# Sums of squares for the background RMS norms: four column groups of TensorE and two adding products instead of eight full-width products

### Which function is being tuned?

```python
def rmsnorm(x, g):
    xf = x.astype(jnp.float32)
    r = lax.rsqrt(jnp.mean(xf * xf, axis=-1, keepdims=True) + RMS_EPS)
    return (xf * r).astype(x.dtype) * g
...
y_p = macaron_half_ffn(y_p, *ffn1)                       # norm 0 inside
q, k, v, u = split_projection(rmsnorm(y_p, mix_norm[i]), w_in[i])   # norm 1
attn = swa_prompt(q, k, v, rel_bias, sinks[i])
ssm, s_re, s_im = s5_block(u, x0, *ssm_w)
y_p = y_p + jnp.concatenate([attn, ssm], axis=-1) @ w_out[i]
y_p = macaron_half_ffn(y_p, *ffn2)                       # norm 2 inside
...
y_prompt = rmsnorm(y_p, final_norm)                      # norm 3
```

### What does the change do?

A norm may now be `split` into two steps, `mp` and `ms`, with a slot of the stream between them. In `mp`, chunk kc is multiplied by 32 columns of the matrix of equal numbers and lands in the 32 PSUM partitions of column group kc mod 4, so that four partial sums stand in the four groups. ScalarE copies them into bf16, VectorE subtracts that copy from PSUM and keeps the rest in bf16 too, and in `ms` two full-width products add the two halves over all 128 partitions; ln gets a scale of 32. The two norms at the start and the last one (128 columns) stay whole; the other 18 are split.

```diff
     def norm_now(self, gi, ti, bank):
-        for _ in self.norm_fin(gi, ti, bank):
+        for _ in self.norm_fin(gi, ti, bank, split=False):
             pass
...
+        if split:
+            self.add('mp', gi, ti, bank, o, n, rb, self.bank[bank], self.rt[rb])
+            self.bank[bank] = [(S.ln, (gi, ti, o))]
+            yield None
+        self.add('ms', gi, ti, bank, o, n, rb, self.bank[bank], self.rt[rb], split)
...
-            fin = Stream(self.final_tile(ti, 4 + k % 2, o, n), 1.0)
+            fin = Stream(self.final_tile(ti, 4 + k % 2, o, n, k < 3), 1.0)
...
@@ the input projection @@
             next(g)
             gs.append(g)
         yield None
+        for g in gs:
+            next(g)
+        yield None
         for _ in gs[0]:
             yield 2.0
...
@@ the end of the output projection @@
             g = self.norm_fin(2, ti, 6 + i % 2)
             next(g)
+            if i == 2:
+                yield None
+                next(g)
             gens.append(g)
+            if i == 1:
+                yield None
+                for g in gens:
+                    next(g)
         yield None
-        for g in gens:
+        for g in gens[-2:] if len(tiles) == 2 else gens[1:]:
             yield from g
...
@@ TensorE @@
+            if kind == 'mp':
                 gi, ti, bank, o, n, rb, had, _ = a
+                en.wait_ge(S.const, 'eps')
+                en.after(had)
+                for kc in range(KC):
+                    g = 32 * (kc % 4)
+                    en.wait_ge(*sqtok(S, gi, kc, ti, o))
+                    mm = e.matmul(ps[bank][g:g + 32, :n], m.ones[:, 0:32], m.hs(kc, ti)[:, o:o + n], start=kc < 4, stop=kc >= 4,
+                                  skip_group_check=True)
+                mm.then_inc(*S.mp((gi, ti, o)))
+
+            elif kind == 'ms' and a[-1]:
+                gi, ti, bank, o, n, rb, _, _, _ = a
+                hl = m.rt[rb].bitcast(BF16)
+                en.wait_ge(S.mhi, (gi, ti, o))
+                en.wait_ge(S.mlo, (gi, ti, o))
+                e.matmul(ps[bank][:, :n], m.ones[:], hl[:, 0:n], start=True, stop=False)
+                e.matmul(ps[bank][:, :n], m.ones[:], hl[:, 512:512 + n], start=False, stop=True).then_inc(*S.ms((gi, ti, o)))
...
@@ ScalarE @@
+            elif kind == 'mp':
+                gi, ti, bank, o, n, rb, _, rt_had = a
+                en.wait_ge(S.mp, (gi, ti, o))
+                en.after(rt_had)
+                e.activation(out=m.rt[rb].bitcast(BF16)[:, 0:n], in_=ps[bank][:, :n], func=AF.Copy).then_inc(*S.mhi((gi, ti, o)))
...
-                e.activation(out=rt[:, :n], in_=ps[bank][:, :n], func=AF.Ln, bias=m.epst[:, 0:1], scale=1.0).then_inc(*S.ln((gi, ti, o)))
+                e.activation(out=rt[:, :n], in_=ps[bank][:, :n], func=AF.Ln, bias=m.epst[:, 0:1], scale=32.0 if split else 1.0).then_inc(*S.ln((gi, ti, o)))
...
@@ VectorE @@
+            elif kind == 'mp':
+                gi, ti, bank, o, n, rb, _, _ = a
+                hl = m.rt[rb].bitcast(BF16)
+                en.wait_ge(S.mhi, (gi, ti, o))
+                e.tensor_tensor(out=hl[:, 512:512 + n], in0=ps[bank][:, :n], in1=hl[:, 0:n], op=sub).then_inc(*S.mlo((gi, ti, o)))
```

More of the change, by code:

```diff
@@ L56 @@
 class Signals:
-    ENGINE = ('const', 'sqa', 'sqd', 'ms', 'ln', 'rstd', 'row', 'gate', 'up', 'silu', 'prod', 'down', 'res',
+    ENGINE = ('const', 'sqa', 'sqd', 'mp', 'mhi', 'mlo', 'ms', 'ln', 'rstd', 'row', 'gate', 'up', 'silu', 'prod', 'down', 'res',
               'proj', 'uev', 'qev', 'kev', 'vproj', 'vev', 'kvo', 'score', 'pexp', 'pv', 'den', 'lnd', 'rden', 'attn',
@@ L67, in __init__ @@
         self.dmas = {}
-        (self.const, self.sqa, self.sqd, self.ms, self.ln, self.rstd, self.row, self.gate, self.up, self.silu, self.prod,
+        (self.const, self.sqa, self.sqd, self.mp, self.mhi, self.mlo, self.ms, self.ln, self.rstd, self.row, self.gate, self.up, self.silu, self.prod,
          self.down, self.res, self.proj, self.uev, self.qev, self.kev, self.vproj, self.vev, self.kvo, self.score,
@@ L461, in norm_now, with norm_fin @@
     def norm_now(self, gi, ti, bank):
-        for _ in self.norm_fin(gi, ti, bank):
+        for _ in self.norm_fin(gi, ti, bank, split=False):
             pass
-    def norm_fin(self, gi, ti, bank, o=0, n=None):
+    def norm_fin(self, gi, ti, bank, o=0, n=None, split=True):
         S = self.S
@@ L468, in norm_fin @@
         rb = (ti + (o > 0)) % 2
-        self.add('ms', gi, ti, bank, o, n, rb, self.bank[bank], self.rt[rb])
+        if split:
[3 more added lines that the diff above has]
+        self.add('ms', gi, ti, bank, o, n, rb, self.bank[bank], self.rt[rb], split)
         self.bank[bank] = [(S.ln, (gi, ti, o))]
@@ L488, in final_gen, with final_tile @@
             yield from self.final_tile(ti, 6 + i % 2)
-    def final_tile(self, ti, bank, o=0, n=None):
+    def final_tile(self, ti, bank, o=0, n=None, split=True):
         n = TT[ti][1] if n is None else n
         kc = 0
-        for c in self.norm_fin(3, ti, bank, o, n):
+        for c in self.norm_fin(3, ti, bank, o, n, split):
             if c is not None:
@@ L1107, in tensor @@
             kind, a = step[0], step[1:]
-            if kind == 'ms':
+            if kind == 'mp':
                 gi, ti, bank, o, n, rb, had, _ = a
+                en.wait_ge(S.const, 'eps')
[13 more added lines that the diff above has]
+                e.matmul(ps[bank][:, :n], m.ones[:], hl[:, 512:512 + n], start=False, stop=True).then_inc(*S.ms((gi, ti, o)))
+            elif kind == 'ms':
+                gi, ti, bank, o, n, rb, had, _, _ = a
                 en.wait_ge(S.const, 'eps')
@@ L1384, in scalar @@
                 e.activation(out=m.hs(kc, ti)[:, o:o + n], in_=m.xs(kc, ti, o, n), func=AF.Square).then_inc(*S.sqa((gi, kc, ti, o)))
+            elif kind == 'mp':
[3 more added lines that the diff above has]
+                e.activation(out=m.rt[rb].bitcast(BF16)[:, 0:n], in_=ps[bank][:, :n], func=AF.Copy).then_inc(*S.mhi((gi, ti, o)))
             elif kind == 'ms':
-                gi, ti, bank, o, n, rb, _, rt_had = a
+                gi, ti, bank, o, n, rb, _, rt_had, split = a
                 rt = m.rt[rb]
```

### What did one profiled run look like?

The page is one execution under the profiler, slowest core; times in us unless marked ns, Lnnn a source line. Parts: engine busy times, 40 slices in busy tenths (PEclk is TensorE's granted clock), DMA queues, the critical chain, the costliest instruction groups (busy, mean ns, idle before and its releaser), DMA issues.

```text
span 1301.9 us, 21868 instructions; the slowest of 8 cores (1291.9 to 1301.9 us)
## 1 busy us (share of the span) xinstructions
PE 1230.4 (95%) x7774; PEld 664.6 (51%) x7774; DVE 668.4 (51%) x1357; ACT 394.3 (30%) x686; POOL 127.1 (10%) x210
## 2 busy tenths in 40 slices
PE   4998999999999899999999799999989998999998
PEld 1443444445664466655556343344445555666666
DVE  3467755561586368643542185578724561222226
ACT  3435211642224422233432114431234441101123
POOL 1112110020000000011200000000011000110000
PEclk9999999999999999999999899999989998999999
DMA  9769743483543244354572253344354268564323
GB/s 192 158 115 225 136 71 66 79 102 38 102 86 65 34 82 89 68 78 66 76 83 44 56 105 52 63 84 87 76 88 82 33 156 150 87 110 80 65 34 138
DMA packets 62264, 117.35 MB, mean 90 GB/s; under 512 B 24072, under 2 KB 30632, under 8 KB 61872
## 3 DMA queue, kind: packets, MB, share of 16 engines
q0 software_dynamic: 43632, 80.79, 40.4%
q1 hardware_dynamic: 18528, 35.18, 9.2%
HBM read 183.39 MB, written 15.37 MB: 153 GB/s over the span
## 4 chain that ended last, share of the span: by engine, by line
PE 80%; DVE 7%; DMA 5%; issue 4%; ACT 4%; DVEq 0%; SPq 0%; ACTq 0%; POOLq 0%
PE ps L1133 42%; PE ps L1145 20%; PE ps L1157 2%; DMA wf<-wgu 2%; PE ps L1345 2%; PE psy L1345 2%; PE psy L1157 2%; DVE hA_s L1574 1%; PE ps L1218 1%; DMA xT_s<-xT 1%; DMA wf<-wd 1%; PE ps L1180 1%; DVE hB_s L1574 1%; PE psy L1198 1%; PE psy L1236 1%
## 5 line engine op out<-in xcount | busy, mean ns | idle before, releaser
L1133 PE MATMUL ps<-hB_s,wf 128*128 128x384 bf16 (+1 forms) x2112 | 331.5, 318 | 7.9 <-DMA wf<-wgu 4.8
L1133 PE MATMUL ps<-hA_s,wf 128*128 128x512 bf16 x1376 | 309.5, 386 | 9.2 <-issue 4.6
L1145 PE MATMUL ps<-aT_s,wf 128*128 128x512 bf16 (+4 forms) x1628 | 304.5, 343 | 3.7 <-DMA wf<-wd 2.6
L1583 DVE TENSOR_TENSOR aT_s<-ps,sg_s 128x512 bf16<-128x512 f32 (+2 forms) x220 | 130.3, 595 | 294.9 <-PE ps L1133 260.2
L1133 PEld LDWEIGHTS ps<-hB_s,wf 128*128 128x128 bf16 x2112 | 206.4, 98 | 130.0 <-issue 14.1
L1400 ACT ACTIVATE sg_s<-ps 128x512 f32<-128x512 f32 (+2 forms) x220 | 114.1, 522 | 480.5 <-PE ps L1133 472.5
L1145 PEld LDWEIGHTS ps<-aT_s,wf 128*128 128x128 bf16 x1628 | 155.0, 98 | 144.2 <-issue 20.0
L1133 PEld LDWEIGHTS ps<-hA_s,wf 128*128 128x128 bf16 x1376 | 135.2, 99 | 176.9 <-issue 24.6
L1591 DVE SCALAR_TENSOR_TENSOR xT_s<-ps,xT_s 128x512 f32<-128x512 f32 (+4 forms) x168 | 95.8, 573 | 173.6 <-PE ps L1145 173.4
L2054 POOL DMA_DIRECT2D wf<-wgu x87 | 46.6, 536 | 679.4 <-PE ps L1133 530.2
L1384 ACT ACTIVATE hB_s<-xT_s 128x384 bf16<-128x384 f32 (+3 forms) x104 | 47.5, 476 | 69.7 <-DVE xT_s L1591 46.5
(11 more groups left out here) (251 smaller groups left out, 983.7 us busy)
## 6 DMA issues: line engine op xcount, KB each, us to landing
wf<-wgu POOLq DMA_DIRECT2D x87, 512.0 KB, 6.2
wf<-wd POOLq DMA_DIRECT2D x59, 352.0 KB, 5.1
scr_tab<-hB_s SPq DMA_DIRECT2D x8, 512.0 KB, 5.4
hA_s<-scr_tab SPq DMA_DIRECT2D x16, 256.0 KB, 4.1
hB_s<-scr_tab SPq DMA_DIRECT2D x16, 256.0 KB, 4.6
yT<-xT_s SPq DMA_DIRECT2D x8, 512.0 KB, 6.8
xT_s<-xT SPq DMA_DIRECT2D x4, 768.0 KB, 7.1
wm_s<-wout POOLq DMA_DIRECT2D x12, 256.0 KB, 4.2
```

What stands on the lines that cost most here:

```text
L1133: mm = e.matmul(ps[b][:, :n], w4[:, u, kc, :], m.hs(kc, ti), start=kc == 0, stop=kc == KC - 1)
L1145: mm = e.matmul(ps[b][:, :n], w3[:, jj, :], m.as_(jj, ti)[:, o:o + n], start=jj == 0, stop=jj == NJH - 1)
L1583: e.tensor_tensor(out=m.as_(jj, ti), in0=ps[UP_BANK[s]][:, :n], in1=m.sg[s % 2][:, :n], op=mul).then_inc(*S.prod(key))
```

### How long did it take before?

| | |
|---|---|
| time, median of 3 | 1301.0 us |
| profiled execution, its own time | 1303.7 us |
| span of its slowest core | 1301.9 us |
| spans of all cores | 1291.9 to 1301.9 us |
| mean granted TensorE clock, by core | 0.986 to 0.991 |
| busy share PE, DVE, ACT, POOL | 95%, 51%, 30%, 10% |

### What did the forecast say?

TensorE was taken to bound the kernel where the change acts. From 1301 us, 10 saved on columns, 2 lost to switching form and 4 to waits gave 1297 us, range 1289 to 1306, with 0.95 for within 2%.

### Faster or slower?

The kernel now needs 2.1% more time.

The change makes the kernel slower: 1326.3 us (1325.0 to 1327.5) against 1299.4 us (1298.1 to 1301.0), ratio 1.0206, 95% interval [1.0186, 1.0226]. That is about 27 us, 24 to 29 by the interval. Some executions fall in a slower state (one of the kernel before took 1431.9 us), and all times and ratios here are of the fast ones alone. The profiled execution's span is 1325.5 us on its slowest core.

The account below looks back on a forecast made before the run.

Parts of the forecast that it names:

- the 8 us (10 less 2) of the forecast: Over 7296 columns of 18 norms, cheaper TensorE products save about 10 us; starting and ending the narrow form takes back 2.
- TensorE bounds the kernel there: Where background norms are woven between feed-forward products, TensorE holds 80% of the chain that ended last; unstreamed columns save time.
- The narrow products run abreast, at about three times the rate: In split norms, 32-column products on four column groups overlap: eight cost 0.43 us instead of 1.30 for 384 columns.
- 0.1 us a norm goes into the change of form: On TensorE, starting and ending the narrow form costs some 0.1 us per split norm, 2 us in all, by estimate.
- The 38 ns a product: Existing 32-column products in the kernel before: 112 of 256 columns take 4.2 us, against 126 ns per full-width one.
- The rival that the forecast named, no overlap: Narrow products streaming 384 or 512 columns do not overlap: 6 us more, 1313 us in all; no separate chance given.
- The two adding products cost 0.33 us for 384 columns: In each split norm, two full-width products add the partial sums, 0.33 us, leaving 0.54 us saved for 384 columns.
- Waits at the hand-overs and the tail: 4 us, 1 to 2 us at each: TensorE soon needs normalised rows at two hand-overs ending the mixed stages and the tail; longer norm chains lose 4 us.
- VectorE and ScalarE have room on average: Per split norm, an added ScalarE copy and VectorE subtraction, near 0.6 us each at 512 columns, fit on both engines.
- The chain of a norm grows by one slot: Each split norm's chain lengthens by over a microsecond and one slot, hurting where TensorE soon needs the rows.

### Why the forecast of 1297 us was wrong

**Main cause of the 27 us.** The split puts a copy on ScalarE and a subtraction on VectorE between two TensorE steps of a norm, and TensorE waits for them where the background stream that holds the norm has no slots left at the end of a stage. That is so for five of the six norms 0 and 2 of half B. With these six summed whole again, and all other norms still split, the kernel went from 1.0206 to 1.0109 of the time before, 12.6 us; with the state-space stream's pace restored first, the same edit was worth 14.7 us. In the trace these waits are 1.72 and 5.38 us at the hand-over from half A to half B in the first block (that stage went from 42.5 to 49.3 us, and back to 42.5 when they were whole) and 1.07 and 5.79 us at the hand-over in the second, with 1.64 us for ScalarE between them (0.80 before).

**Second cause.** The slot that the split adds to half B's input projection delays its state-space stream by one slot. The stream may not go on past its fourth chain while a down stage runs, and with the delay that chain ends just after the down stage has begun, so the stream stands for a whole stage. Restoring only that stream's pace won 6.8 us with the six norms split and 8.8 us with them whole (1.0109 to 1.0041); adding only an empty slot to the kernel before cost 5.7 us (4 to 8). The wait of 15 us that appears in the trace is not its price: in the kernel with the empty slot alone, two earlier stages got 17 us shorter because work had left them.

**The rest** is 5.3 us with both undone and 12 norms still split: 2.2 us stay with only the four norms 2 and 3 of half A split (one of them still waits 3.6 us for its subtraction, though products stand between its steps), so about 3.1 us go with the eight norms of the input projections and the tail, and with the stream's changed pace. How these 3.1 us divide was not tried; TensorE waits 3.2 and 3.8 us for subtractions in the two input projections there, with no product between the two steps of those norms, and in the profiled executions the last stage is 48.4 us instead of 46.0. The stages of the profiled executions add up to only about 2 us over before, where the one of the kernel before was a long one (1303.7 us), so some of the 5.3 us is not located.

**What became of the saving.** It was there. In the profiled executions TensorE was busy for 1230.4 us before and 1229.3 after, but more of the second was at half clock. With the busy time weighted by the granted clock, TensorE's work fell from 1216.6 to 1208.4 us, 8.2 us, against the 8 us (10 less 2) of the forecast. Idle time grew by 24.7 us, and 7.1 us more were lost to the lower clock; the three together are the 23.6 us by which the span grew. These are sums over one profiled core of each kernel, so estimates. With the six norms whole and the stream's pace restored, the same sums (median over the cores) give 6.1 us less work than before, 4.2 us more idle time and 4.7 us more lost to the clock: the saving of the 12 norms was eaten by these two.

Point by point:

- *TensorE bounds the kernel there, so a column saved is time off the end, as long as no new wait is put in its place.* The saving came as forecast; the condition failed. TensorE bounds the kernel on average (95% busy) and not where these norms lie: they lie at hand-overs, where the next product needs the norm's rows. Even where the two steps had other products between them and 1.6 us were saved on TensorE (3.45 to 1.84 us for two norms of 512 columns), the next stage began by waiting 1.94 us for rows from VectorE, and the stage took 79.1 us instead of 78.8.
- *The narrow products run abreast, at about three times the rate, and 0.1 us a norm goes into the change of form.* Right: 16 of 512 columns, two norms, took 0.98 us against 3.45 us for 16 full ones, 3.5 times; a quarter of 3.45 us is 0.86, so the change of form cost about 0.1 us for the two. (The 38 ns a product that the forecast read from the kernel before is a little high: its 4.2 us also hold 16 products of the same form from another buffer, which makes it 33 ns.) The Trainium skill, page "TensorEngine Tiling (Array Packing)", section "Theoretical Speedup", gives up to 4 times for 32 columns; the trace agrees. The rival that the forecast named, no overlap, is refuted by the same measurement.
- *The two adding products cost 0.33 us for 384 columns.* Right at full clock: four of 512 columns took 0.86 us start to start, 0.42 ns a column as forecast. In the changed kernel 12 of the 30 products of the 15 split norms ahead of the tail ran at a granted clock of 0.50, behind waits of 2.39 to 5.79 us, and took twice that. All 30 together were busy for 9.3 us, 7.6 us counted start to start, where the forecast gives 5.4 us, so some 2 us were lost here.
- *Waits at the hand-overs and the tail: 4 us, 1 to 2 us at each.* This is the step that failed, a term of the sum that was much too small. Two hand-overs alone were worth 12.6 to 14.7 us, between 6 and 7 us each: the one behind norm 2 of half B, which the forecast had named, and the one behind norm 0 of half B, which it had not. At the other two places that it named it was not far off: the stage with norm 2 of half A grew by 0.3 us, the last stage by 2.1 us. The forecast added the durations of a copy and a subtraction (near 0.6 us each, and they did take 0.42 to 0.68 us) and left out what stands before them: the subtraction waited behind eight scalings, 4.32 us, on VectorE. The Trainium skill, page "TensorE: Matmul & The Clock Gate", first table, calls VectorE's queue a strict FIFO; the trace agrees, since the subtraction's input was ready at 263.92 us and it started at 268.01.
- *VectorE and ScalarE have room on average.* True (51% and 30% busy) and beside the point, for the same reason.
- *The chain of a norm grows by one slot.* The forecast priced a slot as delay of one norm's rows, and put its effect on other streams at nothing. One slot made the state-space stream stand for a whole down stage, which was worth 6.8 to 8.8 us.

### What carries over to other kernels?

When one TensorE step is cut in two with work of other engines between, look first at the places where the stream that holds it runs out of filler: there the whole chain, with the queue that stands before the new instructions on the other engines, lands on TensorE. A slot in the plan is no filler by itself: look whether products stand in it. In a kernel whose order is planned by slots, an added slot is a change to every stream behind it, so compare the planned orders before and after for what crosses a stage boundary. And a long wait in the trace after may be work that has only moved: read it together with the stages that got shorter.

### What did the runs show of the hardware?

The granted clock falls in these new gaps and stays low for a few microseconds after them, which lengthens the work behind. Stretches of the kernel after (window; its length, busy us of PE, PEld, DVE, ACT, POOL with counts, granted clock, DMA share, GB/s): the wait of the state-space stream, and what came behind it.

```profile
934.70:952.50 17.80, 2.59 (x12) 0.98 (x10) 16.01 (x35) 0.00 (x0) 0.53 (x1) 0.69 0.16 35
952.50:957.00 4.50, 4.43 (x44) 2.98 (x45) 0.00 (x0) 0.14 (x1) 0.00 (x0) 0.50 0.02 4
957.00:966.00 9.00, 9.00 (x40) 3.95 (x39) 5.47 (x9) 3.95 (x6) 1.95 (x4) 0.92 0.36 49
```

TensorE was busy for 2.59 of 17.8 us, and the next 4.5 us ran at 0.50, which is 1.2 GHz: ten full products of 256 columns took 2.32 us there, and 1.26 us for the same ten at 925.66 us, ahead of the gap. Added up over the whole trace in steps of 2 us, busy time times one minus the granted clock is 13.8 us before and 20.9 us after, so up to 7 us of the loss can be clock that the gaps cost; it was not tried by itself.
